# Expert loop of a two-layer decoder trunk: transposes of two blocks together, gates and ups of two blocks in a row, then both down products

### What is the reference?

```python
def swiglu(h, w_gate, w_up, w_down):
    return (jax.nn.silu(h @ w_gate) * (h @ w_up)) @ w_down

def moe_swiglu(h, router, w_gate, w_up, w_down):
    ...
    for e in range(N_EXPERTS):
        out = out + combine[:, e:e + 1].astype(t.dtype) * swiglu(t, w_gate[e], w_up[e], w_down[e])
```

### What does the change do?

`item_order` replaces `block_order` for the experts, on all engines and in the numbering of the units: gate 0, up 0, gate 1, up 1, gate 2, up 2, down 0, down 1, gate 3, up 3, gate 4, up 4, down 2, down 3, gate 5, up 5, gate 6, up 6, down 4, down 5, down 6. The transposes of blocks b-2 and b-1 stand together behind the gate of each even block b from 2 on, and so do the two hidden casts on ACT and the two hidden lows on DVE. Products have three buffers in place of two; the one of blocks 1 and 4 lies in `kv_area`. The dense layer keeps `block_order`.

```diff
+def item_order():
+
+    order = [("gate", 0), ("up", 0)]
+    for b in range(1, BLOCKS):
+        order += [("gate", b), ("up", b)]
+        if b % 2 == 0:
+            order += [("down", b - 2), ("down", b - 1)]
+    return order + [("down", BLOCKS - 1)]
...
-    for kind, b in block_order(BLOCKS):
+    for kind, b in item_order():
...
-        e_prod = [work[0:CAP, (2 + n) * HALF:(3 + n) * HALF] for n in range(2)]
+        e_prod = [area[0:CAP, 2 * HALF:3 * HALF] for area in (work, kv_area)] + [work[0:CAP, 3 * HALF:4 * HALF]]
...
-                        if b >= 1:
+                        if b >= 2 and b % 2 == 0:
+                            hidden_high(b - 2)
                             hidden_high(b - 1)
...
-                    if kind == "gate" and b >= 1:
+                    if kind == "gate" and b >= 2 and b % 2 == 0:
+                        hidden_low(b - 2)
                         hidden_low(b - 1)
                     elif kind == "up":
...
-                        freed(V.tensor_tensor(e_prod[b % 2], e_silu[b % 2], p[0:CAP, :], ALU.mult), ("u", b))
+                        freed(V.tensor_tensor(e_prod[b % 3], e_silu[b % 2], p[0:CAP, :], ALU.mult), ("u", b))
...
-                ins = nc.tensor.transpose(out[:, s * CAP:(s + 1) * CAP], e_prod[b % 2][:, s * P:(s + 1) * P],
+                ins = nc.tensor.transpose(out[:, s * CAP:(s + 1) * CAP], e_prod[b % 3][:, s * P:(s + 1) * P],
...
-                    if kind == "gate" and b >= 1:
+                    if kind == "gate" and b >= 2 and b % 2 == 0:
+                        transposed_hidden(b - 2, i)
                         transposed_hidden(b - 1, i)
```

### What did one profiled run look like?

One profiled execution on the slowest core, in us unless ns is written; L12 is line 12 of the kernel. 1 busy time (PEld: TensorE's weight loads), 2 busy tenths in 40 slices (PEclk: granted clock), 3 DMA queues, 4 the chain that ended last, 5 costly groups with the idle time before them and its releaser, 6 DMA issues.

```text
span 1371.5 us, 18591 instructions
## 1 busy us (share of the span) xinstructions
PE 1356.1 (99%) x6740; PEld 1128.6 (82%) x6740; DVE 1136.4 (83%) x907; ACT 923.0 (67%) x768; POOL 47.8 (3%) x47
## 2 busy tenths in 40 slices
PE   8999999999999999999999999999999999999997
PEld 7888888898778888888888888888888888888885
DVE  6968666577768889888988988898898889889886
ACT  5764343545557777777777877777777777777775
POOL 2000000000000000000000000000000000000000
PEclk9999999999999999999999999999999999999999
DMA  9555655654349999999999999999999999999992
GB/s 322 184 184 179 191 172 166 215 185 138 124 158 373 385 365 362 395 393 358 379 393 370 359 395 384 362 384 393 374 353 395 386 353 391 394 368 372 390 364 117
DMA packets 199226, 429.46 MB, mean 313 GB/s; under 512 B 7030, under 2 KB 40928, under 8 KB 199184
## 3 DMA queue, kind: packets, MB, share of 16 engines
q1 hardware_dynamic: 195824, 417.63, 84.0%
q0 software_dynamic: 2944, 10.16, 2.6%
q10 hardware_dynamic: 416, 1.09, 0.3%
HBM read 421.50 MB, written 7.36 MB: 313 GB/s over the span
## 4 chain that ended last, share of the span: by engine, by line
PE 92%; DVE 4%; issue 2%; ACT 1%; DMA 0%; POOL 0%; DVEq 0%; SPq 0%; POOLq 0%; ACTq 0%
PE bank L1673 89%; PE bank L2193 2%; DVE low L600 1%; PE bank L2162 0%; DMA raw<-in_swa_w_qkv 0%; DVE work L1306 0%; DVE peak L1316 0%; DVE h L1306 0%; ACT work L924 0%; ACT h L924 0%; DVE qT L1294 0%; POOL hid L781 0%; PE bank L1716 0%; PE bank L1913 0%; DVE qT L1289 0%
## 5 line engine op out<-in xcount | busy, mean ns | idle before, releaser
L600 DVE TENSOR_TENSOR low<-raw,high 128x2048 fp32r<-128x2048 f32 (+1 forms) x392 | 887.3, 2276 | 151.7 <-ACT high L578 150.2
L578 ACT CAST high<-raw 128x2048 fp32r<-128x2048 f32 (+1 forms) x395 | 751.9, 1905 | 268.0 <-PE bank L1673 263.3
L1673 PE MATMUL bank<-high,inT 128*128 128x512 f32 (+1 forms) x2032 | 650.4, 391 | 2.0 <-DVE low L594 0.9
L1673 PEld LDWEIGHTS bank<-high,inT 128*128 128x128 f32 x2032 | 380.7, 188 | 84.8 <-DVE low L600 4.2
L1673 PE MATMUL bank<-low,inT 128*128 128x512 f32 (+1 forms) x1016 | 394.1, 388 | 0.0
L1673 PE MATMUL bank<-high,hid 128*128 128x512 f32 x1056 | 337.1, 391 | 0.0
L1673 PEld LDWEIGHTS bank<-high,hid 128*128 128x128 f32 x1056 | 198.2, 188 | 40.9
L1673 PEld LDWEIGHTS bank<-low,inT 128*128 128x128 f32 x1016 | 191.0, 188 | 36.8
L1673 PE MATMUL bank<-low,hid 128*128 128x512 f32 x528 | 205.5, 389 | 0.0
L1673 PE MATMUL bank<-inT,high 128*128 128x512 f32 (+1 forms) x704 | 191.1, 346 | 0.3 <-DVE inT L1201 0.3
L1673 PE MATMUL bank<-inT,low 128*128 128x256 f32 x544 | 144.4, 280 | 0.0
(11 more groups left out here) (211 smaller groups left out, 509.3 us busy)
## 6 DMA issues: line engine op xcount, KB each, us to landing
raw<-in_moe_w_gate SPq DMA_DIRECT2D x112, 1024.0 KB, 7.3
raw<-in_moe_w_up SPq DMA_DIRECT2D x112, 1024.0 KB, 7.5
raw<-in_moe_w_down SPq DMA_DIRECT2D x112, 1024.0 KB, 7.3
raw<-in_sb_w_qkv SPq DMA_DIRECT2D x12, 1024.0 KB, 5.2
raw<-in_ffn_w_down SPq DMA_DIRECT2D x11, 1024.0 KB, 4.9
raw<-in_ffn_w_gate SPq DMA_DIRECT2D x10, 1024.0 KB, 5.3
raw<-in_ffn_w_up SPq DMA_DIRECT2D x10, 1024.0 KB, 5.4
raw<-in_swa_w_qkv SPq DMA_DIRECT2D x4, 1024.0 KB, 9.8
```

The costliest lines, as they stand in the source:

```text
L578: nc.scalar.copy(high[n % SPLIT][:, :, 0:c], raw[r][:, :, 0:c]).then_inc(high_done, 1)
L600: nc.vector.tensor_tensor(low[n % SPLIT][:, :, 0:c], raw[n % RAW][:, :, 0:c], high[n % SPLIT][:, :, 0:c].bitcast(F32), ALU.subtract).then_ ...
L1673: return nc.tensor.matmul(out, lhsT, rhs, start=start, stop=stop, **kw)
```

### How fast was the old version?

| | |
|---|---|
| three runs, us | 1375.31, 1372.76, 1373.52; median 1373.52 |
| profiled execution, us | 1373.35 |
| its span, us | 1371.5 |
| mean granted PE clock | 0.997 |
| expert loop on PE, from its first weight matmul | 406 us to 1360 us |
| start of the items on PE, us | 405.98, 526.49, 645.73, 764.95, 884.14, 1003.34, 1122.55, 1241.75 |

### What was predicted before the run?

TensorE was taken to bound the loop, busy for 120.00 of 120 us. +0.30 us an item in 7 items (+2.1) and -0.19 in the last made +1.9: 1373.35 + 1.9 = 1375.3 us, range 1373.4 to 1377.6.

### Did it help?

New time over old: 1.0021, so close to no change.

The changed kernel takes 1377.12 us, the median of 10 runs (1375.29 to 1377.88), against 1374.20 us for the kernel before, 10 runs beside them (1372.18 to 1375.57). The ratio is 1.0021, with a 95% interval of 1.0013 to 1.0029. A second series beside other runs of before gave 1377.02 us and 1.0017 (1.0009 to 1.0026). The change makes this kernel slower by about 0.2%.

A forecast was written before the change was run, and what follows sets the result against it.

The forecast's parts named there:

- The transposes of block 0 are inside a standing wait: At unit 7, PE waits for low 7 anyway; moving 0.47 us of transposes away gains nothing in 7 items.
- A pair costs 0.91 us, a merge is worth 0.06: At even gates, eight transposes together cost 0.91 us, against 0.486 for each group of four alone.
- +0.30 us an item, -0.19 in the last: Per item, five groups (2.43 us) become three pairs (2.73); in the last item six groups become three pairs.
- No cost by transfers, by the order, by the third buffer: New weight order, up followed directly by gate, and third product buffer in kv_area: each claimed to cost nothing.
- Two hidden casts in a row reach nobody: ACT at even gates: the second cast takes 0.46 us, 0.48 remains to spare, no cost; reaching through was a rival, chance 0.07.
- 24 places: First units after even ups from block 2 on, three an item; excess delay from the second cast would count 24 times.
- The wait for low grows by about 0.5 us at each of seven places, some 6 us in all: PE's waits for DVE's low at the second half of up 1: still 7, each about 0.5 us longer.
- The median: Whole kernel: 1375.3 us forecast for the measured median, which scatter might put off by some 0.7 us.
- the likeliest case: Whole kernel, no rival true: 1374.5 to 1376.8 us by itself, +1.2 to +3.4 us, chance 0.80.
- the edge of 0.2%: Whole kernel: 1376.27 us, above which it counts as slower, 1.0 us above the forecast; chance of slower 0.29.
- The clock: Expert loop: grant stays at 1.00; rival, it falls at sixteen transposes together, 1.6 us in 7 items, 11 us, chance 0.03.

The follow-up runs named there:

- order_only: Changed kernel with the new order kept, but each block turned behind the very next gate, without pairs: 1374.98 us, ratio 1.0002 to before.
- block0_apart: Changed kernel with block 0 turned behind gate 1 again, block 1 alone behind gate 2, other pairs kept: 1373.51 us, ratio 0.9998 to before.
- small_late_new: Changed kernel with VectorE's low 7 right behind low 6, next expert's choice after it, slot sums behind low 8: 1371.04 us, 0.9980 to before.
- transposes_twice: Changed kernel with each hidden transpose made twice into the same place, up to 24 in a row: 1401.41 us, ratio 1.0200 to before.
- small_late_old: Kernel before with only the same move of VectorE's small instructions as in small_late_new: 1372.05 us, ratio 0.9991 to before.

### Why was the prediction right?

1375.3 us were predicted, with a range of 1373.4 to 1377.6; 1377.12 were measured. In differences: +1.9 us were predicted, the ratio says +1.8 to +4.0 us, and the loop of the profiled execution grew by 2.06 us. Point by point:

- *The transposes of block 0 are inside a standing wait.* Right: 0.67 us were to be lost at unit 7 and 0.67 were. order_only and block0_apart give the cost back when the group goes back, small_late_new when the wait goes. Units 3 to 7 last as long in both kernels (11.44 us from 773.11 to unit 7's first matmul, and from 775.76 to 787.20).
- *A pair costs 0.91 us, a merge is worth 0.06.* 0.89 for the pair in the trace; 0.045 and 0.057 a merge by the two experiments.
- *+0.30 us an item, -0.19 in the last.* +0.31 and -0.18.
- *No cost by transfers, by the order, by the third buffer.* order_only: nothing. ScalarE waits for no transfer in any of the tables of waits.
- *Two hidden casts in a row reach nobody.* Right: 0.45 us to spare were found where 0.48 were said. But the prediction read this as the delay that can be borne, and left out that the first matmul of a unit flows only 0.17 us after its low, a number that it had used at unit 7. By that 0.28 could be borne; the two runs with more casts show about 0.2, and what takes the rest is not shown. And it counted 24 places where 17 are exposed.
- *The wait for low grows by about 0.5 us at each of seven places, some 6 us in all.* 6.0 us in the weight loads (0.5 more each); the table shows 3.0 more as idle of the matmuls, the same stretches seen from the other queue.
- *The median.* It stands 1.8 us above the forecast and 0.9 us above the sum of the measured kernel before and what the loop grew by. That is scatter ahead of the loop, next section. It took the median past the top of the likeliest case (1376.8) and past the edge of 0.2% (1376.27), which was given 0.29; that it still lies within the range, 0.5 us from its end, owes something to luck. The growth of the loop, which does not depend on it, is inside the likeliest case (+1.2 to +3.4).
- *The clock.* Right for the loop. Sixteen float32 transposes in a row, and 24 in transposes_twice, ran at a granted clock of 1.00 throughout. The price of 1.6 us that the prediction gave to a fall, from the one ahead of the loop, was the missing grant; in time that fall cost 0.9 us (next section). No run shows a fall within the loop, so its price there stays unmeasured. The sentence of the Trainium skill (TensorE: Matmul & The Clock Gate, Part 4: PE-mode transpose), by which the full clock does not engage for transposes, is not borne out where they stand between long matmuls. Where they are alone, no run here shows it.

### What carries over to other kernels?

Ahead of a merge or a move of cheap PE work, look whether PE waits just behind it: work that ends in a standing wait is free where it is, as far as the wait reaches, and has its full price anywhere else. Find who sets that wait and shorten it first; here a reordering of 1.9 us of small VectorE instructions was worth more than the merge, and turned the merge's loss into a gain of 0.17 us an item. And compare the length of a repeated item in the traces when an effect is as small as the scatter of the runs.

### What did the runs show of the hardware that was not expected?

**The runs lie in heaps, and PE's granted clock ahead of the loop goes with them.** 75 runs of the kernel before, on three occasions: 32 with a mean granted clock of 0.995 or 0.996 took 1375.47 us on average (one of 0.993 is counted here), 43 with 0.997 to 0.999 took 1373.24. The second heap is again two: 27 runs with 0.997 or 0.998 took 1373.60, 16 with 0.999 took 1372.64. Of the changed kernel's 22 runs, 13 were in the lower heap by clock, at 1377.37 us, and 9 in the other at 1375.65. So within heaps the change costs 1.9 and 2.4 us, and the first comparison's 2.9 has 0.5 to 1 us of how the runs fell. In 11 of the 13 profiles the grant falls at one place ahead of the loop: the stretch with the router's 32 matmuls of 8 columns, or the six passes of idle matmuls that both kernels have right behind them. Three windows of the changed kernel's profile:

```profile
392.00:396.00 4.00, 4.00 (x31) 3.92 (x29) 1.41 (x3) 3.97 (x5) 1.16 (x2) 0.80 0.25 93
396.00:400.00 4.00, 4.00 (x8) 2.11 (x9) 2.72 (x15) 1.65 (x1) 0.00 (x0) 0.50 0.44 173
400.00:404.00 4.00, 3.61 (x14) 1.85 (x13) 2.42 (x12) 1.49 (x2) 1.58 (x3) 0.84 0.48 121
```

4 x (0.20 + 0.50 + 0.16) = 3.4 us of grant are missing, at the lower of the two levels (1.2 of 2.4 GHz). By the first of these windows the grant fell at about 394.4, 2.3 us after the first of the 32 matmuls. In the profile of before it fell at about 396.8, in the idle matmuls behind them: the middle window has 0.60, and 1.6 us are missing in it. The profile of small_late_old misses none, in the same code:

```profile
396.00:400.00 4.00, 3.77 (x14) 1.73 (x12) 3.58 (x17) 1.63 (x1) 0.00 (x0) 1.00 0.43 170
```

So the same instructions miss 0, some 1.7 or some 3.4 us of grant from one execution to the next. In time the first step is smaller, in part since PE waits for VectorE more at this place with the full grant (0.8 us in small_late_old, 0.3 in before). From the first of the 16 transposes ahead of the router (at 389.5 in all three) to the loop's first weight matmul:

| profile | grant missing at the router, us | from the transposes to the loop, us |
|---|---|---|
| small_late_old | 0 | 15.59 |
| before | 1.7 | 16.48 |
| changed | 3.4 | 18.22 |

The steps of 0.9 and 1.7 us are close to those between the three heaps of before (1372.64, 1373.60, 1375.47), which suggests, but doesn't show, that each heap has one of the three. The 1.71 us that the changed kernel's profile was longer ahead of the loop are the second step. The router is not the only place, though. The profile of small_late_new (1372.59 us, in the lower heap by its clock of 0.995) misses only 1.7 us at the router, like that of before, but its grant also falls near the start, and its 16 transposes come at 391.71, 2.2 us later than in those three:

```profile
12.00:16.00 4.00, 4.00 (x17) 3.00 (x16) 3.22 (x5) 2.77 (x5) 2.10 (x4) 0.50 1.09 356
```

Three kernels were run on this:

```diff
                 if t % 2 == 0:
                     taken(pe, ("xT", t // 2))
+                if t in (2, 5):
+                    mm(bank[:, USES["places"][0], :], ones[:, :], ones[:, :].unsqueeze(1).to_broadcast([P, 4, P]), True, True)
```

> The changed kernel once more, to see how its times fall by granted clock. The runs of the kernel before so far lie in two heaps: mean granted clock 0.995 or 0.996 at 1375.4 us, and 0.997 to 0.999 at 1373.4 us; in the traces the difference stands at the router, where the grant is halved for 3.4 or for 6.8 us. Theory (the change costs 2.0 us in the loop, the rest of the first comparison is how many runs fell in which heap): within each heap 2.0 us above before, 1377.4 and 1375.4; ratio 1.0015. Rival (the change costs 2.9 us, part of it outside the loop): 2.9 us above before in each heap.

> The kernel with the small instructions of VectorE late (small_late_new) and one more idle matmul of 512 columns (two passes, 0.86 us) in the middle of the router's 32 matmuls of 8 columns. Theory (the grant falls because of that stretch of small matmuls): the halved stretch at 395 us becomes rarer or shorter; 0.86 us is spent and up to 1.7 or 3.4 gained, so between 1 us slower and 1.5 us faster than small_late_new, and the two heaps come closer. Rival (the fall has nothing to do with the router's matmuls): 0.9 us slower, heaps as before.

> As router_fill1 with two idle matmuls, after two and after five eighths of the router's. Theory: the halved stretch is gone in nearly all runs, 1.7 us are spent, and the runs lie within 1 us of each other, at about small_late_new's faster heap plus 0 to 1.7 us. Rival: 1.7 us slower than small_late_new, heaps as before.

change_again: 1377.31 us on average in the lower heap by clock and 1375.43 in the upper, beside 1375.52 and 1373.10 of before: 1.8 and 2.3 us, not 2.9. router_fill1 (`t in (3,)`): 1371.11 us. Five of its 12 runs still took 1373.52 to 1373.75, the other seven 1370.39 to 1371.22. By clock 4 of the 12 are in the lower heap, beside 9 of the 23 of small_late_new, and the profile misses 3.4 us of grant, as that of the changed kernel does. One idle matmul didn't shorten the long fall or make it clearly rarer. router_fill2: 1371.71 us, and all 11 runs in the upper heap by clock, between 1371.35 and 1372.43. Its profile shows full grant at the router:

```profile
396.00:400.00 4.00, 4.00 (x20) 2.48 (x18) 1.73 (x10) 2.06 (x2) 0.00 (x0) 1.00 0.55 211
```

With two idle matmuls the fall at the router is gone in the profile, no run has the lower heap's clock, and the scatter shrinks from 3.6 us (small_late_new, 1369.34 to 1372.96) to 1.1. That the 32 small matmuls bring the fall about is made likely by this, not shown: in the profile of before the grant falls only in the idle matmuls behind them, and one idle matmul among them did little. And the two cost what they save: from the transposes to the loop are 17.30 us, 1.7 more than without a fall and 0.9 less than with the long one. The average of the runs, 1371.81, is no better than the 1371.39 of the 23 runs of small_late_new. What sets the chance of a fall in one execution stays open.
